# Prompt columns of the second output projection inside sample attention, and rows stored by ScalarE's queue

### What does this kernel compute?

```python
yp, pc, psl, pw = nsa_prompt(hp, *w)          # ends with o.reshape(B, T, 1024) @ w_out
ys, sc, ssl, sw = nsa_sample(hs, ..., *w)     # ends with the same product for 8 x 4 tokens
xp, xs = xp + yp, xs + ys
xp = xp + hier_moe(rms_norm(xp, ln_ffn[layer]), *mw)
xs = xs + hier_moe(rms_norm(xs, ln_ffn[layer]), *mw)
...
def hier_moe(xn, w_grp, b_grp, w_exp, b_exp, w_gate, w_up, w_down):
    grp_prob = softmax(x2 @ w_grp + b_grp)        # 4 groups
    exp_logits = x2 @ w_exp + b_exp               # 32 experts
    # the best group, in it the best two experts, and their weights
    h = silu(x2 @ w_gate[e]) * (x2 @ w_up[e])
    y = sum over the two experts of weight * (h @ w_down[e])
```

### What does the change do?

While the scores of sample m are taken, TensorE also multiplies output tile m of the projection for the 512 prompt columns, two of its eight steps with each chunk of scores. VectorE adds the tile to the residual, ScalarE squares it, and after the sample's sums TensorE computes the tile's part of the prompt's logits and square sums, which VectorE collects in `g.routed`. The weight tiles come in one at a time through `g.wo_first`; at the end five of them are loaded again, into `g.mix` (whose prompt columns are no longer needed) and `g.wo_first`, and three into the last expert buffer. The second expert stage then multiplies the 32 sample columns alone. In both expert stages ScalarE's queue, not SyncE's, stores the normed rows. The paths named `by_tile` are those of before, which the first expert stage still takes. The buffer of the compressed scores moves into the bank of the output sums, and waits for them.

```diff
+EARLY_WO = 5
+
+
+def parked_wo(g, n):
+
+    if n == EARLY_WO - 1:
+        return g.wo_first[:, :, :].rearrange("p (a b) c -> p a (b c)", a=2)
+    return g.mix[:, 2 * n:2 * n + 2, 0:SEQ]
+
+
+def moe_stage(nc, g, name, layer, gain0, w_d, early):
...
+        lane_x = rows[0]
...
-        squares = st.sb("squares", [P, TOKENS])
+        if early:
+            rows = [room1[:, s * D_MODEL:(s + 1) * D_MODEL] for s in range(2)]
+            sq_new = room1[:, 2 * D_MODEL:2 * D_MODEL + KT * NEW].rearrange("p (m t) -> p m t", t=NEW)
+            last = weights[2 * MOE_SLOTS - 1].gu[:, :, :].rearrange("p k c -> p (k c)")
+            late_wo = [last[:, n * D_MODEL:(n + 1) * D_MODEL].rearrange("p (k c) -> p k c", c=P)
+                       for n in range(KT - EARLY_WO)]
+        else:
+            squares = st.sb("squares", [P, TOKENS])
...
+                def by_new():
+                    for m in range(KT):
+                        dve.wait_ge(multiplied, m + 1)
+                        x = g.xT[:, m, SEQ:TOKENS]
+                        dve.tensor_tensor(x, new_bank[m % 2][:, 0:NEW], x, ALU.add).then_inc(added, 1)
+                        if m == 0:
+                            dve.wait_ge(rooted, 1)
+                            dve.tensor_tensor(logits[:, 0:TILES, :],
+                                              g.routed[:, 0:TILES * n_log].rearrange("p (t n) -> p t n", n=n_log),
+                                              rstd[:, 0:TILES].unsqueeze(2).broadcast_to([P, TILES, n_log]), ALU.mult)
+                    dve.wait_ge(rooted, 2)
+                    dve.wait_ge(logits_turned, 1)
+                    step(dve.tensor_scalar(logits[0:NEW, TILES, :], new_logits, rstd[0:NEW, TILES:NT], None, ALU.mult))
+                (by_new if early else by_tile)()
...
-                sp.dma_start(wo[1], w_d[1]).then_inc(loaded[1], 16)
+                if early:
+                    for n in range(KT - EARLY_WO):
+                        sp.dma_start(late_wo[n], w_d[EARLY_WO + n]).then_inc(loaded[n], 16)
+                else:
+                    sp.dma_start(wo[1], w_d[1]).then_inc(loaded[1], 16)
...
-                for m in range(2, KT):
-                    sp.wait_ge(multiplied, m - 1)
-                    sp.dma_start(wo[m % 2], w_d[m]).then_inc(loaded[m % 2], 16)
-                    load_piece(sp, m - 2)
-                for n in range(KT - 2, 4 * MOE_SLOTS):
-                    load_piece(sp, n)
-                for t, n in enumerate(rows_of):
-                    sp.wait_ge(rows_out, t + 1)
-                    sp.dma_start(g.d["h_rows"][t * P:t * P + n, :], rows[t % 2][0:n, :]).then_inc(stored[t % 2], 16)
+                pieces = list(range(4 * MOE_SLOTS))
+                if early:
+                    last_slot = [n for n in pieces if n // 4 == MOE_SLOTS - 1 and n % 2]
+                    for n in pieces:
+                        if n not in last_slot:
+                            load_piece(sp, n)
+                    sp.wait_ge(multiplied, KT)
+                    for n in last_slot:
+                        load_piece(sp, n)
+                else:
...
+                def wo_new(m, k):
+
+                    if m >= EARLY_WO:
+                        return late_wo[m - EARLY_WO][:, k, :]
+                    return parked_wo(g, m)[:, k // 4, (k % 4) * P:(k % 4 + 1) * P]
+
+                def route_new(m):
+                    pe.wait_ge(added, m + 1)
+                    if m == 0:
+                        pe.wait_ge(folded, 1)
+                    first = pe.matmul(new_logits, g.xT[:, m, SEQ:TOKENS], router_w[:, m, :], start=(m == 0),
+                                      stop=(m == KT - 1))
+                    pe.wait_ge(squared, m + 1)
+                    second = pe.matmul(new_sums, sq_new[:, m, :], g.const("ones")[:, 0:2], start=(m == 0),
+                                       stop=(m == KT - 1))
+                    return first, second
+
+                def by_new():
+                    turn_rows(0)
+                    turn_rows(1)
+                    for m in range(KT):
+                        if m >= EARLY_WO:
+                            pe.wait_ge(loaded[m - EARLY_WO], 16)
+                        if m >= 2:
+                            pe.wait_ge(added, m - 1)
+                        for k in range(KT):
+                            mm = pe.matmul(new_bank[m % 2][:, 0:NEW], wo_new(m, k), src[:, k, SEQ:TOKENS], start=(k == 0),
+                                           stop=(k == KT - 1))
+                        mm.then_inc(multiplied, 1)
+                        if m:
+                            route_new(m - 1)
+                        if m == KT // 2:
+                            turn_rows(2)
+                            turn_rows(3)
+                    first, second = route_new(KT - 1)
+                    first.then_inc(logits_turned, 1)
+                    second.then_inc(summed, 1)
+                    turn_rows(TILES)
+                (by_new if early else by_tile)()
...
+                def square_new(m):
+                    act.wait_ge(added, m + 1)
+                    act.activation(sq_new[:, m, :], g.xT[:, m, SEQ:TOKENS], ACT.Square).then_inc(squared, 1)
 
                 def rows_copied(t):
                     act.wait_ge(rows_turned, t + 1)
...
                     n = rows_of[t]
                     act.activation(rows[t % 2][0:n, :].rearrange("p (a c) -> p a c", a=2), turned[t % 2][0:n, :, :],
                                    ACT.Copy, scale=rstd[0:n, t:t + 1]).then_inc(rows_out, 1)
-                rows_copied(0)
-                rows_copied(1)
+                    act.wait_ge(rows_out, t + 1)
+                    act.dma_start(g.d["h_rows"][t * P:t * P + n, :], rows[t % 2][0:n, :]).then_inc(stored[t % 2], 16)
+
+                def by_new():
+                    root(0, P, slice(0, TILES),
+                         g.routed[:, TILES * n_log:].rearrange("p (t n) -> p t n", n=2)[:, :, 0])
+                    rows_copied(0)
+                    rows_copied(1)
+                    for m in range(KT):
+                        square_new(m)
+                        if m == KT // 2 - 1:
+                            rows_copied(2)
+                            rows_copied(3)
+                    act.wait_ge(summed, 1)
+                    root(1, NEW, slice(TILES, NT), new_sums[:, 0:1])
+                    rows_copied(4)
...
         ps = [st.ps(f"scores{n}") for n in range(2)]
-        ps_new, ps_cmp = st.ps("new"), st.ps("cmp")
+        ps_new, ps_wo = st.ps("new"), st.ps("wo")
         ps_turn = [st.ps(f"turn{n}") for n in range(2)]
         ps_out, ps_end = st.ps("out_acc"), st.ps("end")
+        ps_cmp = ps_out[:, P:P + 2 * BLOCKS]
+        router_w = st.sb("router_w", [P, KT, N_LOG])
+        sq = st.sb("sq", [P, SEQ])
         win_s, new_s = ps_new[:, 0:WIN_H], ps_new[:, WIN_H:WIN_H + 2 * NEW]
         other_max, whole_sum = ps_new[:, 384:386], ps_end[:, P:P + 2]
         cleared, wo_in = st.sem("cleared"), st.sem("wo_in")
+        router_in, folded = st.sem("router_in"), st.sem("folded")
+        pe_wo = st.line("pe_wo", ["product", "routed"])
+        dve_wo = st.line("dve_wo", ["added", "gathered"])
+        act_wo = st.line("act_wo", ["squared"])
...
                 sp.dma_start(g.wo_first[:, :, :], g.d["nsa_wo"][0]).then_inc(wo_in, 16)
+                sp.dma_start(router_w[:, :, :], g.d["router_w"][1]).then_inc(router_in, 16)
                 for n in range(EARLY_GROUPS, DEC_BATCH * LOAD_GROUPS):
                     freed, window = n - RING_GROUPS, (n - RING_GROUPS) // LOAD_GROUPS + 2
                     if n == LOAD_GROUPS:
                         ring.load_window(sp, 1)
+                    if freed >= 0 and freed % LOAD_GROUPS == 0:
+                        m = freed // LOAD_GROUPS
+                        after(sp, pe_wo, "product", m)
+                        sp.dma_start(g.wo_first[:, :, :], g.d["nsa_wo"][m + 1]).then_inc(wo_in, 16)
                     if freed >= 0:
                         after(sp, pe_sum, f"out {freed % LOAD_GROUPS // 2}", freed // LOAD_GROUPS)
                     ring.load_pages(sp, n)
                     if freed >= 0 and freed % LOAD_GROUPS == LOAD_GROUPS - 1 and window < DEC_BATCH:
                         after(sp, pe_sum, f"out {REST}", window - 2)
                         ring.load_window(sp, window)
-                sp.wait_ge(wo_in, 16)
+                after(sp, pe_wo, "product", KT - 1)
+                for n in range(EARLY_WO):
+                    sp.dma_start(parked_wo(g, n), g.d["nsa_wo"][n].rearrange("p (a b) c -> p a (b c)", a=2)
+                                 ).then_inc(wo_in, 16)
+                sp.wait_ge(wo_in, 16 * (KT + EARLY_WO))
...
+                def project(m, c):
+
+                    if c == 0:
+                        pe.wait_ge(wo_in, 16 * (m + 1))
+                        after(pe, dve_wo, "gathered", m - 1)
+                    per = KT // CHUNKS_KV
```

(190 more changed lines are left out.)

8 lines of the change are left out of this document (5 added, 3 removed).

### What does the profiler show before the change?

How to read it: one execution, slowest core, us unless ns; L and a number is a source line. 1 busy time by engine, 2 the same in 40 slices (tenths; PEclk the granted TensorE clock), 3 DMA queues, 4 the chain that set the end, 5 groups by cost and what they waited for, 6 DMA issues and landing times. The chain is left out here.

```text
span 1978.2 us, 34736 instructions
## 1 busy us (share of the span) xinstructions
PE 1584.5 (80%) x12711; PEld 1150.1 (58%) x12711; DVE 775.8 (39%) x1818; ACT 518.2 (26%) x1359; POOL 194.5 (10%) x287
## 2 busy tenths in 40 slices
PE   4999987788869688877699978886766689698774
PEld 3888877677747445444587765653433366345442
DVE  1888652356641311111234346665545422211112
ACT  2121582123210212111221116775211111122110
POOL 0111002212110031111200000000000000311110
PEclk8999995888869789999799978998778879799997
DMA  3777764300016779995466450004899838599995
GB/s 127 246 251 255 256 224 181 135 30 5 5 54 239 276 319 423 424 424 244 158 193 206 144 206 1 1 2 170 287 354 356 315 136 325 186 413 424 425 413 170
DMA packets 130922, 445.20 MB, mean 225 GB/s; under 512 B 22033, under 2 KB 27666, under 8 KB 112722
## 3 DMA queue, kind: packets, MB, share of 16 engines
q1 hardware_dynamic: 114562, 423.05, 56.6%
q0 software_dynamic: 11008, 17.89, 2.5%
q10 hardware_dynamic: 5200, 2.23, 0.4%
HBM read 426.97 MB, written 44.42 MB: 238 GB/s over the span
## 5 line engine op out<-in xcount | busy, mean ns | idle before, releaser
L436 PE MATMUL proj_acc<-h_gdn,proj_w 128*128 128x272 f32 x1024 | 238.5, 395 | 13.9 <-DMA proj_w<-in_gdn_w 13.9
L436 PEld LDWEIGHTS proj_acc<-h_gdn,proj_w 128*128 128x128 f32 x1024 | 196.3, 192 | 55.0 <-DMA proj_w<-in_gdn_w 14.4
L2373 PE MATMUL nfront_acc<-mix,nfront_w 128*128 128x272 f32 x640 | 153.3, 400 | 0.0
L2016 PE MATMUL moe_acc<-moe_gu,mix 128*64 128x256 f32 x1024 | 126.3, 409 | 22.5 <-DMA moe_gu<-in_w_gate_up 19.7
L2373 PEld LDWEIGHTS nfront_acc<-mix,nfront_w 128*128 128x128 f32 x640 | 123.8, 194 | 26.4 <-issue 0.4
L2016 PE MATMUL moe_acc<-moe_gu,moe_room 128*64 128x256 f32 x1024 | 116.8, 387 | 13.6 <-issue 13.6
L2016 PEld LDWEIGHTS moe_acc<-moe_gu,mix 128*64 128x64 f32 x1024 | 85.3, 148 | 68.2 <-issue 39.4
L2016 PEld LDWEIGHTS moe_acc<-moe_gu,moe_room 128*64 128x64 f32 x1024 | 81.0, 140 | 54.7 <-issue 25.8
L290 DVE TENSOR_REDUCE first_sums<-proj_raw 128x2560 f32 (+1 forms) x32 | 98.6, 3081 | 29.4 <-DMA proj_raw<-in_cmp_pool 29.4
L290 DVE TENSOR_REDUCE nsa_past_c<-nfront_raw 128x64 f32<-128x2048 f32 x20 | 45.7, 2286 | 122.4 <-DMA nfront_raw<-in_cmp_pool 122.4
L1861 POOL COPY moe_src<-moe_table 128x4 uint32 (+1 forms) x36 | 6.6, 188 | 846.3 <-DVE moe_table L1763 846.3
(11 more groups left out here) (552 smaller groups left out, 2705.2 us busy)
## 6 DMA issues: line engine op xcount, KB each, us to landing
moe_gu<-in_w_gate_up SPq DMA_DIRECT2D x64, 2048.0 KB, 24.2
moe_down<-in_w_down SPq DMA_DIRECT2D x64, 1024.0 KB, 27.1
ring_rest_kv<-in_slc_pool SPq DMA_DIRECT2D x184, 256.0 KB, 5.0
proj_raw<-in_cmp_pool SPq DMA_DIRECT2D x176, 256.0 KB, 3.7
nfront_raw<-in_cmp_pool SPq DMA_DIRECT2D x80, 256.0 KB, 3.4
ring_kv_first<-in_slc_pool SPq DMA_DIRECT2D x72, 256.0 KB, 5.0
proj_w<-in_gdn_w SPq DMA_DIRECT2D x32, 512.0 KB, 4.2
nfront_w<-in_nsa_w SPq DMA_DIRECT2D x20, 512.0 KB, 3.3
```

Source lines behind the costliest of these rows:

```text
L436: mm = pe.matmul(acc[s][:, a, 0:HALF], w[s][:, k, :], g.hT[:, k, a * HALF:(a + 1) * HALF], start=(k == 0), stop=(k == KT - 1))
L2016: mm = pe.matmul(gu_bank[m][H, 0:FF], ln.xT[:, k, H], w.gu[:, k, m * FF:(m + 1) * FF], start=(k == 0), stop=(k == KT - 1))
L2373: mm = pe.matmul(acc[s][:, a, 0:HALF], w[s][:, k, :], g.hT[:, k, a * HALF:(a + 1) * HALF], start=(k == 0), stop=(k == KT - 1))
```

### What were the times without the change?

| what | value |
|---|---|
| time, median of 3 runs | 1974.33 us (1968.22 to 1974.52) |
| profiled execution: its time, its span | 1980.08 us, 1978.2 us |
| TensorE matmul, weight load: busy share of the span | 80%, 58% |
| VectorE, ScalarE: busy share of the span | 39%, 26% |
| read from and written to memory | 426.97 MB, 44.42 MB |
| granted TensorE clock, mean over the execution | 0.881 |

### What happened to the run time?

New time over old: 1.0036, so close to no change.

| | before | after |
|---|---|---|
| time, median of 20 runs | 1968.89 us (1961.82 to 1974.52) | 1975.86 us (1969.96 to 1981.03) |
| profiled execution: its time, its span | 1980.08, 1978.2 us | 1973.03, 1971.2 us |
| TensorE matmul, busy time | 1584.5 us | 1615.0 us |

After to before is 1.0036, 95% interval 1.0022 to 1.0049: 7 us slower. The median of before shown earlier, 1974.33, came from three runs. The two profiled executions stand in the other order than the medians: that of before was a long one, 11 us above its median, and reached the first expert stage 6.5 us later than that of after, on code that is the same in both.

The account below looks back on a forecast made before the run. Sample attention was taken as close to two limits, transfers (0.96 to 0.97 busy at 347 GB/s) and TensorE at a low clock. Expert stage -39 us, eight samples +18 us: -21 us, trusted slightly less, so 1955 us, range 1936 to 1977.

Parts of the forecast that it names:

- The gain in the expert stage: Second expert stage: eight output tiles, 65 us in all, shrink to 26 us with 32 columns each, about 39 us less.
- the clock would rise and give back about 3.5 us a sample: Sample attention: denser TensorE work raises the granted clock from 0.81 to 0.84, returning about 3.5 us per sample.
- 9.8 us of added work: Sample attention: 7.2 us for one tile's 512 columns plus 2.6 us of short passes per sample, 78 us in all.
- The share that falls into waits: Sample attention: part of TensorE's roughly 8.5 us idle per sample takes added work; unstated, implied by 2.2 us net growth.
- The product's steps: Sample attention: multiplying one output tile's 512 prompt columns, 7.2 us per sample.
- the routing passes: Sample attention: 16 short TensorE passes for routing and squares, 2.6 us per sample.
- The stores: Expert stages: storing rows from ScalarE starts earlier, may stall the squares behind a store; counted as nothing.
- The first sample's tile: Sample attention: no separate term; every sample counted 2.2 us longer, at 29.7 us, about 18 us over eight.
- The case that I named for the other side: Clock near 0.8, no wait filled: sample 5.5 us longer, expert-stage tiles 4.5 us each, 1989 us; chance of slower 0.13.

### Why was the prediction wrong?

The forecast was 21 us less; the kernel took 7 us more, near the slow end of the range that I gave (1936 to 1977).

The main cause: the projection's steps were put in front of each chunk of scores, where VectorE, which masks the chunk, then had to wait for TensorE every time, and not into TensorE's own waits for VectorE and ScalarE. Over seven samples VectorE waited 48.8 us for scores, at each of 28 chunks; in a kernel that has only the stores moved it waited 18.3 us, 8 times, while TensorE itself waited 18.2 us for transfers. Sample attention grew by 42 us (6.3 + 35.0 + 0.9, against that kernel), and the expert stage gave back 41 us in its front, of which 3.6 us were lost again at the experts. With the same steps moved into TensorE's waits VectorE waited 7.0 us for scores, the kernel took 1934.47 us instead of 1975.86, and a sample 26.9 us instead of 33.0.

- **The gain in the expert stage came out near the forecast, in part by luck.** I had forecast 39 us less, all of it from the output tiles; the stretch from the stage's start to the end of routing fell by 41.1 us, and 37.5 us with the experts, which took longer. From the start to the end of the last tile it fell by 31.4 us only (66.0 with the stores alone, 34.6 after), because a tile of 32 columns takes 3.87 us, not 3.3. The other 9.7 us came from the routing behind the tiles, for which the sum had no term: with the stores alone TensorE waits 7.6 us there for ScalarE's copies of the rows, and after the change four of the five row tiles are turned and copied ahead of the output tiles or between them.
- **The step that failed: the clock would rise and give back about 3.5 us a sample.** I had put a sample at 29.7 us, 2.2 us more: 9.8 us of added work, less 3.5 us by the clock, and so, though the sum does not say it, 4.1 us that fall into waits. It took 33.0 us, 5.0 us more than with the stores alone (28.0). The share that falls into waits was about right: TensorE's idle time fell by 4.5 us a sample, mostly in waits for transfers (18.2 of 31.6 us over seven samples, of which none is left). But its busy time, which was to rise by 9.8 - 3.5 = 6.3 us, rose from 128.84 us in seven samples to 195.42, by 9.5 us each. The product's steps were busy for 63.1 us over seven samples, 9.0 each in place of the 7.2 I had, the routing passes for 2.1 in place of 2.6, and the work that was there before became faster by about 9.0 + 2.1 - 9.5 = 1.6 us, not 3.5. The price of the product hangs on the clock too: in one sample of the kernel after, the first two of its steps took 3.50 us and the next two 1.94, in windows (shown further down) with a clock of 0.68 and of 1.00:

```profile
1507.91 3.50 PE L3219 MATMUL satt_wo<-mix,wo_first 128*128 128x512 f32 x4
...
1512.60 1.94 PE L3219 MATMUL satt_wo<-mix,wo_first 128*128 128x512 f32 x4
```

- **The clock stayed low where the waits stayed.** Over the samples the granted clock went from 0.79 to 0.85 only. The three waits for VectorE and ScalarE still took about 5 us a sample. Windows of the kernel after within one sample (TensorE's busy time first, the clock third from the end) show where it was lost:

```profile
1489.90:1498.00 8.10, 6.42 (x78) 4.95 (x78) 2.42 (x6) 3.99 (x11) 0.00 (x0) 0.58 0.30 109
1498.00:1506.70 8.70, 7.09 (x132) 5.67 (x128) 3.55 (x14) 1.57 (x4) 0.00 (x0) 1.00 1.00 336
1506.70:1512.00 5.30, 5.30 (x30) 1.87 (x30) 2.92 (x13) 0.00 (x0) 0.00 (x0) 0.68 1.03 381
1512.00:1522.80 10.80, 9.35 (x42) 2.73 (x38) 5.48 (x8) 0.00 (x0) 0.00 (x0) 1.00 1.05 395
```

  It was low after the waits for the maximum and the exponents (1.76 and 1.69 us) and again after the routing passes and the wait for the blocks' weights (1.61 us). With the same steps in those waits it was 0.94; TensorE's busy time then rose by 6.9 us a sample, close to the 6.3 I had, and its idle time fell by 8.0.
- **Program order is what made the place matter.** The Trainium skill says on its page "PSUM — Partial Sum Buffer", section "Engine vs sequencer instructions", that matmuls start and complete in program order. The trace agrees. In the kernel after, the steps of the last chunk stood ahead of its scores, and the swap of the maxima behind them waited 1.76 us for VectorE; with two steps between scores and swap, and two behind it, TensorE's rows follow one another without a wait from the second on. The kernel after first, then the kernel with the steps moved:

```profile
1487.02 1.06 PE L3208 MATMUL satt_scores<-ring_rest_kv,nsa_qb 128*32 128x512 f32 x8
...
1489.85 0.38 PE L3271 MATMUL satt_new<-satt_both_max,consts 128*128 128x2 f32 x2 [1.76 <-DVE satt_both_max L3493]
```

```profile
1494.43 1.06 PE L3208 MATMUL satt_scores<-ring_rest_kv,nsa_qb 128*32 128x512 f32 x8 [1.75 <-issue]
1495.43 1.98 PE L3218 MATMUL satt_wo<-mix,wo_first 128*128 128x512 f32 x4
1497.25 0.39 PE L3270 MATMUL satt_new<-satt_both_max,consts 128*128 128x2 f32 x2
1497.50 1.96 PE L3218 MATMUL satt_wo<-mix,wo_first 128*128 128x512 f32 x4
1499.32 1.36 PE L3300 MATMUL satt_turn<-consts,satt_s_all 128*128 128x128 f32 x8
```

- **It was the product, not what came with it.** With half of its steps left out a sample took 29.7 us, 3.3 us less. With 14 of the 16 routing passes left out for seven of eight tiles it took 32.3, 0.65 us less.
- **The stores were rightly counted as nothing.** Moved alone to ScalarE's queue they gave 1968.87 us, 0.9995 of before (0.9976 to 1.0015).
- **The first sample's tile was priced like the others and cost more.** It took 6.3 us, not 2.2: TensorE's busy time from the norm of the compressed keys to the first maximum rose by 7.0 us (19.22 to 26.23), and almost none of that fell into a wait.
- **The case that I named for the other side was near in size, not in kind.** It had no wait filled, a sample 5.5 us longer, the clock near 0.8 and tiles of 4.5 us in the expert stage. The sample did become 5.0 us longer, but with 4.5 us of waits filled and a clock of 0.85, and a tile took 3.87 us.

The 3.6 us lost at the experts are not settled. TensorE waited 8.4 us for the first gathered rows, against 5.1 us with the stores alone, while weights of the last buffer, which the change asks for late, were still arriving; no run here separates this.

### What carries over to other kernels?

Work moved into a stretch with idle time paid here by where it stood in the engine's own order: list the engine's waits in one period of the loop, and put the pieces behind the instruction that each wait follows, ahead of the one that waits. Idle time in a sum of busy shares is no room by itself; here the same 64 steps, with their routing, cost 42 us in sample attention in one order and 0.3 us in the other, in which 56 of them were moved (36.0 + 188.5 + 17.2 = 241.7 us against 28.4 + 195.9 + 17.1 = 241.4, both by the marks of their traces, from the norm of the compressed keys to the second expert stage). A gain expected from a higher clock should be counted only for stretches whose waits the change fills.

### What did the runs show of the hardware that I had not expected?

- The clock was low without a wait. In the expert stage of the kernel after, products of 32 columns kept TensorE busy for all of this window, at the lower level, 1.2 GHz; the kernel with the stores alone, multiplying 544 columns per tile, ran its projection at a mean of 0.97:

```profile
1645.00:1672.00 27.00, 27.00 (x142) 26.33 (x143) 1.15 (x6) 3.69 (x9) 0.00 (x0) 0.50 1.01 426
```

```profile
1597.60:1673.00 75.40, 72.81 (x333) 55.57 (x333) 16.74 (x48) 9.99 (x17) 0.00 (x0) 0.97 0.75 294
```

  Ahead of the first window the clock had been higher, 0.85 from 1642 to 1645 us, and TensorE had waited 0.57 us there. The kernel with the steps moved shows it without any wait: in its expert stage TensorE was busy without a gap from 1593.9 to 1628.4 us, and the clock rose to 1.00 for one tile of 32 columns and fell back to 0.50:

```profile
1619.40:1621.60 2.20, 2.20 (x22) 2.04 (x21) 0.19 (x1) 1.41 (x3) 0.00 (x0) 1.00 0.99 424
...
1624.30:1628.40 4.10, 4.10 (x24) 4.00 (x24) 0.38 (x2) 0.23 (x1) 0.00 (x0) 0.50 1.01 430
```

  What held it low is open; no run changes the width of these products alone.
  The page "TensorE: Matmul & The Clock Gate" of the Trainium skill, section "What's actually happening", says that the clock gate follows how busy the engine has been; a busy share of 27.00 in 27.00 us beside 0.50 does not fit with that if busy is read from the profile.
- A transfer share of 0.95 to 0.97 at 343 to 347 GB/s, over windows of 50 us in sample attention of the kernel before, was not the transfers' limit: with the waits filled the page loads and the weight tiles together ran at 375 to 377 GB/s, at a share of 1.02. A weight tile of 0.52 MB in a sample of 26.9 us is 19 GB/s of that, so most of the rise is the tile; the pages alone came at about 356 GB/s.
